# A hybrid decoder layer on eight cores: the last eight tiles of the down product in block order, blocks of 448/380/212 tokens, and a final norm in operations of four tiles

### What does this kernel compute?

```python
def rmsnorm(x, w):
    xf = x.astype(jnp.float32)
    y = xf * lax.rsqrt(jnp.mean(xf * xf, axis=-1, keepdims=True) + EPS)
    return (y * w.astype(jnp.float32)).astype(x.dtype)

def swiglu(h, w_gate, w_up, w_down):
    a = (h @ w_gate).astype(jnp.float32)
    b = (h @ w_up).astype(jnp.float32)
    return (jax.nn.silu(a) * b).astype(h.dtype) @ w_down

# in trunk(): x is (tokens, 2048), m the output of the mixer
x = x + m
x = x + swiglu(rmsnorm(x, norm_ffn[l]), w_ffn_gate[l], w_ffn_up[l], w_ffn_down[l])
...
return rmsnorm(x, norm_final), ...
```

### Which lines change?

The last part's down product gets blocks of its own (`FBL`, 448/380/212 tokens; the other products keep 348/346/346) and an order of its own: tiles 0 to 7 for all blocks in turn, tiles 8 to 15 block by block. The sums of block b-1 stand after tile 9 of block b. ScalarE multiplies each finished tile by the norm's weight, in place, behind its square. VectorE's norm is then one tensor-tensor product with RST for four tiles, four for a block: those of block 0 stand after tiles 12 to 15 of block 1, those of block 1 after tiles 12 and 14 of block 2 and at the end. Each of these releases one store. Besides, in the very first weights of the feed-forward part (f = 0, j = 0) both halves of the features are taken for a block before the next block.

```diff
+FBL = [(0, 448), (448, 828), (828, 1040)]
...
+def last_order():
+    return [(nt, b) for nt in range(8) for b in range(3)] + [(nt, b) for b in range(3) for nt in range(8, 16)]
+
+def ffn_order(f, j):
+    halves = range(2 if j < 5 else 1)
+    if f == 0 and j == 0:
+        return [(q, b) for b in range(3) for q in halves]
+    return [(q, b) for q in halves for b in range(3)]
...
 (TensorE)
-            for nt, b in (column_order() if f == 3 else [(nt, b) for nt in range(16) for b in range(3)]):
+            for nt, b in (last_order() if f == 3 else [(nt, b) for nt in range(16) for b in range(3)]):
                 columns(("FD", f, nt, b), ("FD", f, nt // 2), 11, nt, b)
-                if f == 3 and nt == 13 and b:
-                    column_sums(("RF", b - 1), b - 1, 48 + acc_at[b - 1])
-        column_sums(("RF", 2), 2, 48 + acc_at[2])
+                if f == 3 and nt == 9 and b:
+                    column_sums(("RF", b - 1), b - 1, 48 + 24 + 8 * b)
+        column_sums(("RF", 2), 2, 96)
...
 (ScalarE)
-        for nt, b in column_order():
+        for nt, b in last_order():
             squares(("FD", 3, nt, b), nt, b)
-            if nt == 13 and b:
+            w.wait_ge(sq_ready, sq[0])
+            xs = X1T[:, nt, FBL[b][0]:FBL[b][1]]
+            act.activation(out=xs, in_=xs, func=AF.Copy, scale=CST[:, C_NFIN + nt:C_NFIN + nt + 1]).then_inc(xw_ready, 1)
+            if nt == 9 and b:
                 w.wait_ge(h2_ready, 48)
                 rstd(("RF", b - 1), b - 1)
         rstd(("RF", 2), 2)
...
 (VectorE)
+        def final_norm(b, g):
+            t0, t1 = FBL[b]
+            w.wait_ge(col_rstd, 4 + b)
+            w.wait_ge(xw_ready, 24 + 8 * (b + 1))
+            xs = X1T[:, 4 * g:4 * g + 4, t0:t1]
+            dve.tensor_tensor(out=xs, in0=xs, in1=RST[b][:, 0:t1 - t0].unsqueeze(1).broadcast_to([128, 4, t1 - t0]), op=ALU.mult).then_inc(y_ready, 1)
+
+        order = last_order()
         for x, (nt, b) in enumerate(order):
...
             add_columns(("FD", 3, nt, b), nt, b)
             if x:
-                add_squares(*order[x - 1])
-            if nt == 14 and b:
-                norm_columns(b - 1, C_NFIN, X1T, 3 + b, y_ready)
-        add_squares(*order[47])
-        norm_columns(2, C_NFIN, X1T, 6, y_ready)
+                add_squares(*order[x - 1], FBL)
+            if b == 1 and nt >= 12:
+                final_norm(0, nt - 12)
+            elif b == 2 and nt in (12, 14):
+                final_norm(1, nt // 2 - 6)
+        add_squares(*order[47], FBL)
+        final_norm(1, 2)
+        final_norm(1, 3)
+        for g in range(4):
+            final_norm(2, g)
...
 (SyncE)
-        for b, (t0, t1) in enumerate(FB):
+        for b, (t0, t1) in enumerate(FBL):
             for g in range(4):
-                w.wait_ge(y_ready, 16 * b + 4 * g + 4)
+                w.wait_ge(y_ready, 4 * b + g + 1)
                 sp.dma_start(out=yv[:, 4 * g:4 * g + 4, t0:t1], in_=X1T[:, 4 * g:4 * g + 4, t0:t1]).then_inc(y_out, 16)
```

More of the change, by code:

```diff
@@ L300, in tables @@
             slab(("FU", f, j), 1)
[L301 to L304, removed]
+            for q, b in ffn_order(f, j):
+                group(("FG", f, j, q, b), eight, ("FG", f, j))
+                group(("FU", f, j, q, b), eight, ("FU", f, j))
         for cg in range(8):
             slab(("FD", f, cg), 1)
-        for nt, b in (column_order() if f == 3 else [(nt, b) for nt in range(16) for b in range(3)]):
+        for nt, b in (last_order() if f == 3 else [(nt, b) for nt in range(16) for b in range(3)]):
             group(("FD", f, nt, b), eight, ("FD", f, nt // 2))
-            if f == 3 and nt == 13 and b:
+            if f == 3 and nt == 9 and b:
                 group(("RF", b - 1), eight)
@@ L436, in build_program @@
     FT = [Fv(O_LATE + i * 1408, 348) for i in range(2)]
-    SQ = [Fv(O_LATE + 2816 + i * 1408, 348) for i in range(2)]
-    ACC = [Fv(O_LATE + 5632 + i * 1408, 348) for i in range(3)]
-    RST = [Fv(O_LATE + 9856 + i * 1408, 348) for i in range(3)]
+    SQ = [Fv(O_LATE + 2816 + i * 1792, 448) for i in range(2)]
+    ACC = [Fv(O_LATE + 6400 + i * 1792, 448) for i in range(3)]
+    RST = [Fv(O_LATE + 11776 + i * 1792, 448) for i in range(3)]
     def hx(t0, t1):
@@ L489, in build_program @@
     mt_ready = sem("mt_ready"); y_ready = sem("y_ready")
-    sq_ready = sem("sq_ready"); acc_ready = sem("acc_ready"); col_rstd = sem("col_rstd"); h2_ready = sem("h2_ready")
+    sq_ready = sem("sq_ready"); acc_ready = sem("acc_ready"); col_rstd = sem("col_rstd"); h2_ready = sem("h2_ready"); xw_ready = sem("xw_ready")
     act_own = sem("act_own"); dve_own = sem("dve_own")
@@ L726, in columns @@
         def columns(key, slab_key, nk, nt, b):
-            t0, t1 = FB[b]
+            t0, t1 = (FBL if key[:2] == ("FD", 3) else FB)[b]
             wv = slab(slab_key, nk * 256).rearrange("p (k n) -> p k n", k=nk)
@@ L737, in column_sums @@
             w.wait_ge(acc_ready, n_acc)
-            n = FB[b][1] - FB[b][0]
+            t0, t1 = (FBL if key[0] == "RF" else FB)[b]
+            n = t1 - t0
             pe.matmul(begin(key)[:, 0:n], lhsT=ONES, rhs=ACC[b][:, 0:n], start=True, stop=True).then_inc(gemm_done, 1)
@@ L754, in _ @@
                 wu = slab(("FU", f, j), KT * ncols).rearrange("p (k n) -> p k n", k=KT)
-                for q in range(ncols // 128):
-                    for b, (t0, t1) in enumerate(FB):
-                        w.wait_ge(h2_ready, 16 * (b + 1))
-                        features(("FG", f, j, q, b), wg, q * 128, 128, HT[:, :, t0:t1])
-                        features(("FU", f, j, q, b), wu, q * 128, 128, HT[:, :, t0:t1])
+                for q, b in ffn_order(f, j):
+                    t0, t1 = FB[b]
+                    w.wait_ge(h2_ready, 16 * (b + 1))
+                    features(("FG", f, j, q, b), wg, q * 128, 128, HT[:, :, t0:t1])
+                    features(("FU", f, j, q, b), wu, q * 128, 128, HT[:, :, t0:t1])
             emptied_of(("FU", f, 5, 0, 2))
-            for nt, b in (column_order() if f == 3 else [(nt, b) for nt in range(16) for b in range(3)]):
+            for nt, b in (last_order() if f == 3 else [(nt, b) for nt in range(16) for b in range(3)]):
                 columns(("FD", f, nt, b), ("FD", f, nt // 2), 11, nt, b)
-                if f == 3 and nt == 13 and b:
-                    column_sums(("RF", b - 1), b - 1, 48 + acc_at[b - 1])
-        column_sums(("RF", 2), 2, 48 + acc_at[2])
+                if f == 3 and nt == 9 and b:
+                    column_sums(("RF", b - 1), b - 1, 48 + 24 + 8 * b)
+        column_sums(("RF", 2), 2, 96)
     @block.scalar
@@ L972, in squares @@
         def squares(key, nt, b):
-            t0, t1 = FB[b]
+            t0, t1 = (FBL if key[0] == "FD" else FB)[b]
             w.wait_ge(emptied[gt.bank[key]], gt.use[key] + 1)
@@ L995, in _ @@
             for j in range(6):
[L996 to L1004, removed]
-        for nt, b in column_order():
+                for q, b in ffn_order(f, j):
+                    t0, t1 = FB[b]
+                    key, ku = ("FG", f, j, q, b), ("FU", f, j, q, b)
+                    o = gemm(key)[:, 0:t1 - t0]
+                    r = len(past)
+                    if r >= 2:
+                        w.wait_ge(emptied[gt.bank[past[r - 2]]], gt.use[past[r - 2]] + 1)
+                    past.append(ku)
+                    act.activation(out=FT[r % 2][:, 0:t1 - t0], in_=o, func=AF.Silu).then_inc(emptied[gt.bank[key]], 1)
+        for nt, b in last_order():
             squares(("FD", 3, nt, b), nt, b)
-            if nt == 13 and b:
+            w.wait_ge(sq_ready, sq[0])
+            xs = X1T[:, nt, FBL[b][0]:FBL[b][1]]
+            act.activation(out=xs, in_=xs, func=AF.Copy, scale=CST[:, C_NFIN + nt:C_NFIN + nt + 1]).then_inc(xw_ready, 1)
+            if nt == 9 and b:
                 w.wait_ge(h2_ready, 48)
@@ L1275, in _, with add_squares @@
         sq = [0]
-        def add_squares(nt, b):
-            n = FB[b][1] - FB[b][0]
+        def add_squares(nt, b, blocks=FB):
+            n = blocks[b][1] - blocks[b][0]
             w.wait_ge(sq_ready, sq[0] + 1)
@@ L1307, in _ @@
             for j in range(6):
[L1308 to L1314, removed]
+                for q, b in ffn_order(f, j):
+                    t0, t1 = FB[b]
+                    n = t1 - t0
+                    kg, ku = ("FG", f, j, q, b), ("FU", f, j, q, b)
+                    w.wait_ge(emptied[gt.bank[kg]], gt.use[kg] + 1)
+                    dve.tensor_tensor(out=MT[:, j * 2 + q, t0:t1], in0=FT[r % 2][:, 0:n], in1=gemm(ku)[:, 0:n], op=ALU.mult).then_inc(emptied[gt.bank[ku]], 1)
+                    r += 1
             if f < 3:
@@ L1320, in _ @@
                         add_columns(("FD", f, nt, b), nt, b)
+        def final_norm(b, g):
[5 more added lines that the diff above has]
+        order = last_order()
         for x, (nt, b) in enumerate(order):
-            key = ("FD", 2, nt, b)
```

(11 more changed lines are left out.)

### Where does the old version spend its time?

How to read it: one execution, slowest core, us unless ns; L and a number is a source line. 1 busy time by engine, 2 the same in 40 slices (tenths; PEclk the granted TensorE clock), 3 DMA queues, 4 the chain that set the end, 5 groups by cost and what they waited for, 6 DMA issues and landing times.

```text
span 2358.6 us, 40842 instructions; the slowest of 8 cores (2353.2 to 2358.6 us)
## 1 busy us (share of the span) xinstructions
PE 2203.2 (93%) x15452; PEld 1461.5 (62%) x15452; DVE 789.5 (33%) x1762; ACT 528.6 (22%) x1214; POOL 200.9 (9%) x190
## 2 busy tenths in 40 slices
PE   3789999998999999989999979999999999999993
PEld 2566666665666666656666646666666666666662
DVE  3644545555434323412223441121113111311155
ACT  3323343434535534211111211000100001001031
POOL 0000000000000010211110000010001000100100
PEclk9999999999999999989999989999999999999997
DMA  9547646586455556978878537566756675766466
GB/s 228 158 60 133 116 122 109 131 118 140 87 74 99 88 70 95 136 96 77 81 79 125 66 46 75 66 80 79 79 60 85 71 77 64 91 77 74 57 73 145
DMA packets 393918, 223.38 MB, mean 95 GB/s; under 512 B 139872, under 2 KB 389232, under 8 KB 391408
## 3 DMA queue, kind: packets, MB, share of 16 engines
q0 software_dynamic: 328624, 132.21, 51.4%
q1 hardware_dynamic: 65104, 88.56, 12.8%
HBM read 317.69 MB, written 35.26 MB: 150 GB/s over the span
## 4 chain that ended last, share of the span: by engine, by line
PE 86%; DVE 5%; DMA 5%; issue 2%; ACT 2%; DVEq 0%; SPq 0%; ACTq 0%; POOL 0%; POOLq 0%
PE ps L538 51%; PE ps L732 17%; PE ps L561 7%; PE ps L723 5%; DVE arena L1291 2%; DMA arena<-w_bup 2%; DMA rs<-arena 1%; PE ps L661 1%; PE ps L671 1%; DMA arena<-xp 1%; DMA arena<-w_in 1%; DMA arena<-sr 1%; DVE arena L1036 1%; DVE arena L1026 0%; DVE arena L1240 0%
## 5 line engine op out<-in xcount | busy, mean ns | idle before, releaser
L538 PE MATMUL ps<-arena 128*128 128x346 bf16 (+2 forms) x8144 | 1256.4, 314 | 0.0
L538 PEld LDWEIGHTS ps<-arena 128*128 128x128 bf16 x8144 | 791.1, 98 | 427.3 <-issue 10.0
L732 PE MATMUL ps<-arena 128*128 128x346 bf16 (+1 forms) x2880 | 427.9, 312 | 5.6 <-DVE arena L1313 3.9
L732 PEld LDWEIGHTS ps<-arena 128*128 128x128 bf16 x2880 | 282.0, 98 | 152.1 <-issue 8.4
L561 PE MATMUL ps<-arena 128*128 128x256 bf16 (+1 forms) x2176 | 266.9, 278 | 3.4 <-DVE arena L1036 3.0
L1313 DVE TENSOR_TENSOR arena<-arena,ps 128x348 bf16<-128x348 f32 x132 | 68.1, 516 | 546.2 <-PE ps L538 546.2
L1004 ACT ACTIVATE arena<-ps 128x348 f32<-128x348 f32 x132 | 60.8, 461 | 790.7 <-PE ps L538 790.7
L561 PEld LDWEIGHTS ps<-arena 128*128 128x128 bf16 (+1 forms) x2176 | 207.3, 99 | 48.1 <-issue 21.4
L1273 DVE TENSOR_TENSOR arena<-arena,ps 128x346 f32<-128x346 f32 (+1 forms) x240 | 123.9, 516 | 266.6 <-PE ps L732 266.6
L723 PE MATMUL ps<-arena 128*128 128x346 bf16 (+1 forms) x768 | 121.2, 314 | 13.2 <-DMA arena<-w_bup 11.6
L1265 DVE TENSOR_TENSOR arena<-ps,arena 128x346 f32<-128x346 f32 (+1 forms) x96 | 49.9, 520 | 218.1 <-PE ps L723 214.7
(11 more groups left out here) (110 smaller groups left out, 1270.0 us busy)
## 6 DMA issues: line engine op xcount, KB each, us to landing
arena<-w_in POOLq DMA_DIRECT2D x24, 1024.0 KB, 14.0
arena<-w_fd POOLq DMA_DIRECT2D x32, 704.0 KB, 8.6
arena<-w_in POOLq DMA_DIRECT2D x40, 512.0 KB, 10.5
arena<-w_fg POOLq DMA_DIRECT2D x20, 1024.0 KB, 13.7
arena<-w_fu POOLq DMA_DIRECT2D x20, 1024.0 KB, 16.6
arena<-sr SPq DMA_DIRECT2D x64, 256.0 KB, 3.0
rs<-arena SPq DMA_DIRECT2D x64, 256.0 KB, 3.2
arena<-xoT SPq DMA_DIRECT2D x4, 2080.0 KB, 21.0
```

Source lines behind the costliest of these rows:

```text
L538: ins = pe.matmul(o, lhsT=wv[:, kt, c0:c0 + m], rhs=h[:, kt, :], start=kt == 0, stop=kt == KT - 1)
L732: ins = pe.matmul(o, lhsT=wv[:, kt, (nt % 2) * 128:(nt % 2) * 128 + 128], rhs=MT[:, kt, t0:t1], start=kt == 0, stop=kt == nk - 1)
```

### What were the times without the change?

| | us |
|---|---|
| time, median of 3 runs (lowest, highest) | 2362.32 (2360.08, 2362.73) |
| time of the profiled execution | 2360.11 |
| its span on the slowest core, core 1 | 2358.6 |
| spans of the eight cores | 2353.2 to 2358.6 |
| PE busy, in the span | 2203.2 (93%) |
| DVE busy / ACT busy | 789.5 / 528.6 |
| L732, the matmuls of the down product, x2880 | 427.9 |
| L739, the sums over features: first start in the last part | 2307.51 |
| L1291, the 16 operations of a norm, first start in the last norm | 2311.49 |
| L1440, the 12 stores of the output: first and last issue | 2313.6, 2347.8 |
| L1440, issue to landing: least, median, most | 5.4, 9.8, 13.8 |

### What happened to the run time?

The kernel needs nearly the same time, 0.41% less.

| | before | after |
|---|---|---|
| median of 20 runs each (us) | 2359.93 | 2352.94 |
| ratio, with 95% interval | | 0.9959 (0.9939 to 0.9978) |
| last SiLU's start to the first store's issue, mean of 8 cores | 77.2 | 71.5 |
| ... to the first store of block 1 | 92.6 | 89.7 |
| ... to the last store's issue | 111.3 | 101.6 |

The account below looks back on a forecast made before the run. TensorE, behind it a chain held up by VectorE's norms, and beside it the stores were taken to bound the kernel. Last norm 9 us earlier, stores take most back: 6 us less, 5.3 with short matmuls, 2357.0 us; 8 in 10 within 2352.5 to 2361.5.

Parts of the forecast that it names:

- The stores of blocks 1 and 2 set the end: End of the kernel: stores a second bound beside the chain, DMA engines full from 2330 us at 173 to 232 GB/s.
- VectorE's norms as the bound of the chain, and a last norm 9 us earlier: Last down product: VectorE's norms of 7.9 us hold up TensorE; last norm to end at 2338.5 instead of 2347.7 us.
- The single operation of four tiles of 448 tokens: VectorE's final norm: about 1.9 us for four tiles of 448 tokens, elements at the rate of the old operations.
- TensorE standing 5 us, once, and then some microseconds at the low clock: Sums of block 1: VectorE lags by some 4 to 6 us, TensorE stands 5 us once, then runs at low clock.
- The stores taking part of it back: After the chain: blocks 1 and 2, 4.85 MB, take 24 us and end near 2352.5 instead of 2358.6 us.
- The first store of block 1 was put at 2327.5 us: Tail after the change: block 1 begins to leave at about 2327.5 us.
- 200 GB/s as what the DMA engines can do when full: Stores of blocks 1 and 2: they ran at about 200 GB/s before, and the same rate was taken for after.
- Short matmuls of 212 tokens: Last down product: may cost 1 us more than their tokens say, a weight load taking 0.1 us against 0.09 streaming.
- The way to a slower kernel by these matmuls and by small packets: 0.12 us per short matmul costs 5.6 us, 848-byte packets leave stores under 2 us gain: 2366 us; slower by over 0.2%: 0.07.
- The new order at the start of the feed-forward part giving nothing: Start of the feed-forward part: no gain, since TensorE runs there without a gap beside the norm.
- ScalarE having room for the multiplications: Last down product: ScalarE has room for its 48 multiplications by the norm's weight.

### Why was the prediction right in its direction and wrong in its size?

The prediction was 2357.0 us, 5.3 less than before and within 2352.5 to 2361.5. Measured were a median of 2352.94 us, at the very edge of that range, and 9.7 us less than before (ratio 0.9959, 0.9939 to 0.9978). All of it lies in the tail, the time from the start of ScalarE's last SiLU to the end, which fell from 123.8 to 113.9 us on the mean of eight cores. All times below that have no other origin are counted from that SiLU.

**The main cause.** The stores of blocks 1 and 2 set the end in both kernels, as the prediction had it. They begin 2.9 us earlier (the first one of block 1 at 89.7 us instead of 92.6), since the chain of feature sums and norms runs ahead of where it was, and from there they take 24.2 us instead of 31.2, since block 0 now carries more of the tokens. Of these 7.0 us, 4.5 are what the bytes say (4.85 MB instead of 5.67), and 2.5 come from a higher mean rate (182 to 200 GB/s), whose cause isn't shown. The last store is issued 9.7 us earlier too (101.6 instead of 111.3), but that alone doesn't move the end. With the weight put on by VectorE in one-tile operations again, the last issue came 4.4 us later and the tail grew by 0.6. With the old block sizes in the new order, the last issue came 2.6 us earlier and the tail grew by 0.9; the first store of block 1 came 5.0 us earlier there, but then had the old 5.67 MB behind it and took 30.1 us. With only four tiles by block, as before, that first store came 4.4 us later than after the change, and the tail was 3.3 us longer.

Why the stores are the bound at all is a second thing that the runs showed: they are slow in blocks whose borders in the output are no multiple of 32 bytes. Moving only these borders, to 352/352/336 tokens in the kernel before and from 828 to 832 in the kernel after, took 8.7 and 6.4 us off the tails (5.7 and 6.7 us off the median span of a core). With fast stores in both, the change is worth 115.1 - 107.5 = 7.6 us, which is the chain. Whether the cost of slow stores itself got smaller isn't settled: by the tails it fell by 2.3 us, by the core spans it rose by 1.0.

**VectorE's norms as the bound of the chain, and a last norm 9 us earlier: right.** By the last issue it was 9.7 us. TensorE waits 9.4 us ahead of the two late sums instead of 16.0, and the last norm ends 4.8 us behind the last root instead of 8.0. The single operation of four tiles of 448 tokens was put at 1.9 us; it measured 2.02, and 2.86 us passed from one to the next with an addition and a sum of squares between. The Trainium skill, "VectorE: DVE Perf Modes", section "The TRN2 errata — SBUF-src ops pay a fixed extra latency per instruction", has (N+151)/0.96 for an fp32 tensor-tensor addition. For 1792 elements that gives 2024 ns; the trace's 2018 for the product agrees.

**TensorE standing 5 us, once, and then some microseconds at the low clock: half right.** It stood 5.33 us ahead of the sum of block 1, and then 4.06 us more ahead of the last one, since VectorE had two norms of block 1 (1.73 us each) between the last additions. Behind the first wait the granted clock was 0.79 on the mean of 7 us, and 66 matmuls of 212 tokens took 7.7 us, where a step of 0.091 us at full clock makes 6.0. The time of the chain's end held all the same.

**The stores taking part of it back: the step that failed.** The prediction said that the stores would take most of the chain's 9 us back, and in its sum let them take 3 us, which left 6 and, with the short matmuls, 5.3. On the mean of eight cores they took nothing back: the drain, from the last issue to the end, was 12.5 us before and 12.3 after. The mechanism was the right one, blocks 1 and 2 by their bytes behind the first store of block 1, and 200 GB/s, 24 us, is what they took after the change. The terms around it were off. The first store of block 1 was put at 2327.5 us, which is 91.1 us behind the SiLU of core 1, and went out at 89.7: 1.4 us. The sum itself is rounded up: 2327.5 us and 4.85 MB at 200 GB/s end at 2351.75, not at 2352.5: 0.8 us. The short matmuls were put at 0.7 us and cost nothing. And the time before was read on core 1 alone, whose tail was the shortest of eight with 122.1 us against a mean of 123.8, so that the slower stores of the other cores (182 GB/s on the mean, 193 on core 1) were not in it: 1.7 us. Together these are the 4.6 us between 5.3 and 9.9. Core 1 itself gained 8.4 us in the tail, and there the drain did grow, from 10.8 to 12.2 us.

**What lay under it.** The prediction took 200 GB/s as what the DMA engines can do when full. That was a symptom: the same stores with borders at multiples of 32 bytes ran at about 350 GB/s, landed in 3.5 to 4.1 us instead of 6 to 11, and left the last issue where it was. So the 24 us came out right by luck, since one border lies badly after the change too: with that border at token 832 it was 17.7 us. The first four stores of the kernel before, which begin at byte 0 and end at 1392, had shown rates between 216 and 367 GB/s; that unevenness was there to be asked about. The Trainium skill, "Collectives: The Full Stack", section "Rules for kernel authors", asks for buffers aligned to 32 bytes, with the reason "Prevents HW read-modify-write". The runs agree with the number, for each piece of a row and not only for a buffer, and can't show what the hardware does inside.

**Short matmuls of 212 tokens: the 0.7 us taken off for them was not there.** A round of three blocks took 4.85 us in tiles 0 to 7 with 448/380/212 tokens (additions at 2266.92 and 2271.77) and 4.85 with 348/346/346 before (2280.29 and 2285.14). One matmul of 212 tokens followed another after 0.091 us at full clock. The way to a slower kernel by these matmuls and by small packets fell with it: pieces of 832 bytes ran at 323 to 339 GB/s when they lay well.

**The new order at the start of the feed-forward part giving nothing: right,** 888.3 us before and 888.1 after up to the last SiLU. **ScalarE having room for the multiplications: right;** VectorE waits 0.7 us in all for ScalarE's squares in the tail of core 1.

**The sizes.** With 348/346/346 in the new order the chain ended 2.6 us earlier, not later, but the stores from block 1 on took 30.1 us instead of 24.2, and the tail was no shorter. So 448/380/212 cost the chain time, since VectorE's norms of 448 tokens fall behind TensorE's groups, and earned it back with fewer bytes behind block 0. The border at token 448 is a multiple of 32 bytes by luck; what it gave wasn't tried apart. How the 9.7 us of the chain divide exactly among order, form and sizes isn't settled: undone one at a time they are 4.6, 4.4 and -2.6, which makes 6.4; no run tried pairs. Whether the start or the end of a piece matters, and whether on the reading or the writing side, wasn't tried apart either. Inside the kernel's buffer the source rows begin 16 bytes past a multiple of 32 in the fast kernels, and the slow pieces of 848 bytes begin there at a multiple of 32, so a rule of 32 bytes for the source doesn't explain it.

### What carries over to other kernels?

Before reading a DMA rate as the ceiling, compare the rates of stores in the same kernel and look at where their pieces begin and end in the output: a border moved by four tokens, to a multiple of 32 bytes, was worth 6.4 us here, against 7.6 for the shorter chain once the stores are fast. When the end of a kernel has a chain of compute and a queue of stores behind it, find which of the two is the bound, on all cores, and count the queue from the store that starts it: with the norm's weight put back on VectorE the last issue moved by 4.4 us and the end by 0.6. A final norm hides better when more tiles are left after each block: eight tiles by block instead of four took 4.6 us off the last issue and 3.3 off the end.

### What did the runs show of the hardware?

- Stores from SBUF in pieces of 1384 bytes with borders off a multiple of 32 bytes ran at about 150 to 220 GB/s for a core with all eight writing (only in the last slices of the kernel before at 245 to 351); pieces of 1344 to 1408 bytes with borders at multiples of 32 ran at 330 to 375. With pieces of 848 and 832 bytes it was 158 to 210 and 323 to 339. The DMA share reads full (9 in tenths) in both, so a full share doesn't mean that bytes move at the best rate.
- The first store of block 1, with no other ahead of it, landed in 5.7 us with both borders off (348/346/346 tokens) and in 3.6 us with both well (352/352/336), on the mean of eight cores.
- A multiple of 64 wasn't needed (1376 and 2784 bytes), nor one of 256. The Trainium skill, "DMA: Bandwidth & Descriptors", section "How a descriptor splits into AXI transactions", has reads that start off a multiple of 256 bytes cost further beats of 32 bytes. The rows are 4160 bytes apart in the kernel's buffer, which the stores read, and in the output, so most pieces of every block start off such a multiple on both sides, and the stores of all three blocks of 352/352/336 tokens still made about 350 GB/s.
- Pieces that begin well and end badly lie between: block 0 before (0 to 1392) landed in 6.2 us, against 3.5 to 3.9 with both ends well and 10.6 with the later blocks' (which queue behind one another, so that the figure isn't of one store alone).
